# Three moves in the instruction order of a differential-attention layer

## What was changed

TensorE: the transposition of the new weights moves from behind the first half of the key transposes to a place ahead of the mean squares, and the prompt scores move from ahead of the transposes of the prompt weights to behind them. VectorE: the copy of the prompt output moves ahead of the copies of the past weights. The order in which each PSUM area is filled stays as it was.

```diff
 # b_tensor, in each period
         if p.scored:
             duo_scores(*p.scored)
+        if p.valued:
+            new_weights(*p.valued)
         if p.norm:
             mean_squares(*p.norm)
         if p.unit:
             past_keys(*p.unit, 0)
-        if p.valued:
-            new_weights(*p.valued)
         if p.slot == 0:
             multiply_new_x(pe, k, s0, u0, 1)
...
         if p.unit:
             past_keys(*p.unit, 1)
-            prompt_scores(*p.unit)
         if p.before:
             prompt_weights(*p.before)
+        if p.unit:
+            prompt_scores(*p.unit)
         if p.valued:
             duo_values(*p.valued)
 # b_vector, in each period
         if p.slot_before is not None:
             slot_result(p.slot_before)
+        if p.two_before:
+            prompt_out(*p.two_before)
         if p.valued:
             past_weights(*p.valued)
-        if p.two_before:
-            prompt_out(*p.two_before)
```

## The program it belongs to

```python
def diff_attn_prompt(q, k, v, lam):          # causal, blocks of 128 queries, 8 heads x 2 maps
    s = einsum('bqhcd,bkhcd->bhcqk', qblk, k) * scale
    p = softmax(where(mask, s, -inf))
    w = p[:, :, 0] - lam * p[:, :, 1]
    return einsum('bhqk,bkhe->bqhe', w, v)

def diff_attn_sample(q, k, v, k_past, v_past, lam):   # 1024 past tokens in 8 pages of each of 8 sequences
    p = softmax(concat([q k_past^T, mask(q k^T)]) * scale)
    w = p[:, :, 0] - lam * p[:, :, 1]
    return w[..., :n_past] v_past + w[..., n_past:] v

out = (rms_norm(o) * (1 - lam_init) * silu(gate)) @ out_w
```

## Baseline

| | |
|---|---|
| median of 3 runs | 1607.71 us (1606.78 to 1609.25) |
| the profiled execution | 1609.25 us, span 1607.5 us |
| TensorE matmuls (PE) busy | 1449.2 us, 90% |
| weight loads (PEld) | 1317.7 us, 82% |
| VectorE (DVE) | 1010.8 us, 63% |
| ScalarE (ACT) | 719.2 us, 45% |
| GpSimd (POOL) | 604.3 us, 38% |
| mean granted TensorE clock | 0.927 |
| chain that ended last | PE 54%, DVE 26%, ACT 6%, issue 6%, SPq 3%, DMA 2% |

### One profiled run, no edit

How to read it: one execution, slowest core, us unless ns; L and a number is a source line. 1 busy time by engine, 2 the same in 40 slices (tenths; PEclk the granted TensorE clock), 3 DMA queues, 4 the chain that set the end, 5 groups by cost and what they waited for, 6 DMA issues and landing times.

```text
span 1607.5 us, 33454 instructions
## 1 busy us (share of the span) xinstructions
PE 1449.2 (90%) x12546; PEld 1317.7 (82%) x12546; DVE 1010.8 (63%) x2168; ACT 719.2 (45%) x1399; POOL 604.3 (38%) x722
## 2 busy tenths in 40 slices
PE   5999879999999987959899999999998789899985
PEld 4998779888888875749789888988987689799875
DVE  4467571456655666565748778877977454646756
ACT  1567242443444343412525455454644322367732
POOL 2465433222222210125424435444544445346631
PEclk6999879999999998969779999999999699899998
DMA  3322132667667666523122324323333132223221
GB/s 116 85 71 83 56 103 85 202 211 216 204 194 234 187 208 199 152 79 84 40 80 56 107 57 122 106 69 110 106 104 88 43 95 88 92 58 85 70 70 56
DMA packets 282536, 179.71 MB, mean 112 GB/s; under 512 B 18906, under 2 KB 280826, under 8 KB 282376
## 3 DMA queue, kind: packets, MB, share of 16 engines
q1 hardware_dynamic: 282376, 177.58, 37.5%
HBM read 160.67 MB, written 16.86 MB: 110 GB/s over the span
## 4 chain that ended last, share of the span: by engine, by line
PE 54%; DVE 26%; ACT 6%; issue 6%; SPq 3%; DMA 2%; POOL 1%; ACTq 0%; DVEq 0%; POOLq 0%
PE proj L197 7%; PE proj L1752 7%; PE proj_lo L1752 6%; PE proj_lo L197 6%; PE proj L985 4%; PE proj_lo L985 3%; DVE conv L2242 3%; PE r L996 3%; PE x L1080 2%; DVE rms L1418 2%; DVE m L2271 1%; DVE st L2341 1%; DVE m L2287 1%; POOL w_low L172 1%; PE s L1008 1%
## 5 line engine op out<-in xcount | busy, mean ns | idle before, releaser
L172 POOL TENSOR_TENSOR w_low<-w_raw,w_high 128x256 fp32r<-128x256 f32 x608 | 520.0, 886 | 882.3 <-ACT w_high L163 882.3
L163 ACT ACTIVATE w_high<-w_raw 128x1024 fp32r<-128x1024 f32 x152 | 160.4, 1055 | 140.0 <-PE proj_lo L1752 52.2
L1752 PE MATMUL proj<-xh,w_high 128*128 128x288 f32 x440 | 137.7, 313 | 0.0
L1752 PE MATMUL proj<-xl,w_high 128*128 128x288 f32 x440 | 132.9, 302 | 0.0
L1752 PE MATMUL proj<-xh,w_low 128*128 128x288 f32 x440 | 132.4, 301 | 0.0
L1752 PE MATMUL proj_lo<-xh,w_high 128*128 128x256 f32 x440 | 128.8, 293 | 0.0
L1752 PE MATMUL proj_lo<-xl,w_high 128*128 128x256 f32 x440 | 125.6, 285 | 0.0
L1752 PE MATMUL proj_lo<-xh,w_low 128*128 128x256 f32 x440 | 124.5, 283 | 0.0
L1752 PEld LDWEIGHTS proj_lo<-xh,w_high 128*128 128x128 f32 x440 | 84.8, 193 | 11.7 <-issue 11.7
L1752 PEld LDWEIGHTS proj<-xh,w_high 128*128 128x128 f32 x440 | 86.0, 196 | 2.6 <-issue 1.5
L1752 PEld LDWEIGHTS proj<-xh,w_low 128*128 128x128 f32 x440 | 85.9, 195 | 0.0
(11 more groups left out here) (477 smaller groups left out, 4401.2 us busy)
## 6 DMA issues: line engine op xcount, KB each, us to landing
k_pages<-in_cache_k SPq DMA_DIRECT2D x256, 128.0 KB, 2.6
v_pages<-in_cache_v SPq DMA_DIRECT2D x256, 128.0 KB, 2.3
w_raw<-in_c_in_w SPq DMA_DIRECT2D x48, 512.0 KB, 3.9
w_raw<-in_a_in_w SPq DMA_DIRECT2D x32, 512.0 KB, 4.0
w_raw<-in_b_in_w SPq DMA_DIRECT2D x32, 512.0 KB, 4.3
w_raw<-in_a_out_w SPq DMA_DIRECT2D x16, 512.0 KB, 3.9
st<-in_state_ssd_h SPq DMA_DIRECT2D x16, 512.0 KB, 4.8
out_ssd_h_sample<-st SPq DMA_DIRECT2D x16, 512.0 KB, 6.1
```

The costliest lines, as they stand in the source:

```text
L163: act.activation(k.wh[par][:], k.raw[par][:], ACT.Copy).then_inc(k.sem["w_hi"], 1)
L172: step = pool.tensor_tensor(k.wl[par][:, tiles, :], k.raw[par][:, tiles, :], k.wh[par][:, tiles, :], ALU.subtract)
L1752: mm = pe.matmul(out, w[par][:, i, :], x[:, i, cols], start=first and opens and i == 0 and n == 0, stop=last and i == KT - 1 and n == 2, s ...
```

## A guess before measuring

The prediction took TensorE, nearly back to back in program order, to bound the attention layer. Moved waits of 9 and 14 us sum to 23, less 3 for key-page waits: 1607.7 + 20 = 1628 us, range 1615 to 1637.

## Measured

The kernel now needs 1.7% more time.

| | before | after |
|---|---|---|
| median | 1608.48 us (1606.78 to 1611.06, 4 runs) | 1635.77 us (1633.18 to 1638.23, 4 runs) |
| ratio | | 1.0171, 95% interval 1.0155 to 1.0186 |
| span of the profiled execution | 1607.5 us | 1630.4 us |
| its attention layer, first start of its projection to last start of its output matmul | 229.0 to 724.2: 495.2 us | 226.2 to 745.6: 519.4 us |

A forecast was written before the change was run, and what follows sets the result against it.

The forecast's parts named there:

- TensorE runs nearly back to back: Attention layer: TensorE works in program order, so every wait before its instructions lengthens the layer unless a later wait absorbs it.
- The first two moves: Key transposes wait for past weights copied later, new weights' transposition hidden inside: 0.6 us in each of 15 odd periods, 9 us.
- The swap, put at 14 us: Prompt weights' transposes wait for ScalarE's third key copy, which the scores covered: about 0.45 us in 31 periods, 14 us.
- The forecast's own two waits: TensorE idle until ScalarE's third key copy ends: 0.27 us (odd) and 0.49 us (even), plus about 0.1 us for release.
- The 3 us taken off: Deducted from the 23 us sum, because some falls where TensorE later waits anyway for key pages.
- The strongest rival: Periods end on VectorE's normalisation and page loads, undelayed; x released earlier shortens duo scores' wait: about 1605 us; faster 0.05.

## Afterwards

### Why the prediction was right, and where its terms were off

The forecast was 1628 us, 20 us slower, within 1615 to 1637; measured were 1635.77 us, 27.3 us slower. The direction and the main mechanism held, and the size was short by a quarter.

**The main cause.** The swap of the prompt weights' transposes with the prompt scores. The transposes write the PSUM bank that ScalarE's third key copy reads; the scores, which need no such bank, used to run while that copy ended. Behind the swap in most periods TensorE idles 0.56 to 0.58 us (even) or 0.34 us (odd), and it waits 19.2 us in all for this copy in the profiled execution, where it was 0.6 us before; 5.3 us of waits that the scores had for the past softmax are gone in return. With the swap alone the kernel took 1621.65 us (13.7 us more, interval 10.3 to 18.0) and its attention layer 16.6 us more. That ScalarE's copy is what holds TensorE is shown by making it dearer: with one more copy of the same block ahead of it the kernel with the swap took 1639.22 us, 17.6 us more, and the kernel without the swap only 5.1 us more.

**That TensorE runs nearly back to back, so that a wait lengthens the layer at once: right, nearly everywhere.** The layer grew from 495.2 to 519.4 us, while TensorE's busy time in it stayed at 449.2 and 450.95 us. The Trainium skill, page "PSUM — Partial Sum Buffer", section "Engine vs sequencer instructions", states that matmuls start and complete in program order and that the queues of ScalarE and VectorE are strictly first in, first out. By that rule an instruction that is ready stands still behind one that waits, and the trace agrees on both engines: the scores start at 503.81, behind transposes that had waited 0.56 us, and VectorE's copies of the past weights start at 509.56 us, behind a copy that it had waited 3.05 us to begin.

**The first two moves, put at 9 us: near in size, and wrong in nearly half of the periods on what holds TensorE.** The prediction had the key transposes wait for the past weights, which VectorE now copies later, and the early transposition of the new weights hidden inside that wait. With both moves and no swap the kernel took 6.8 us more (ratio 1.0046). But the transposition isn't harmless: moved alone it cost 8.7 us, and VectorE's order alone 8.2 us. Both hold up the same key transposes, and the later of the two waits is what counts: at n = 1 they start 0.66 us later with the transposition alone, and 0.83 us later with VectorE's order alone and with both. In periods with mean squares (n = 3 and 7) that matmul covers VectorE's delay (0.23 and 0.10 us are left), and there it is the transposition that costs: 0.62 us at n = 3, and 0.71 us at n = 7, where VectorE first finishes a gate projection before it copies the prompt output. In the full change it is 1.12 us at n = 7, as there the swap makes that gate later.

**The swap, put at 14 us: right in kind, short in the even periods.** It puts TensorE 17.2 us behind in the layer, and the kernel with the swap alone took 13.7 us more. The forecast's own two waits average 0.48 us, and not the 0.45 it took, which would be 15 us over 31 periods. For odd periods 0.37 us was forecast, and 0.38 to 0.39 us was measured. For even periods it was 0.59 us, and TensorE fell behind by 0.61 to 0.63 us in half of them and 0.81 us in the others. A consequence was left out: the later scores make ScalarE's softmax later, and behind it the squares and the gate's tanh. At n = 7 VectorE waits for that tanh ahead of its copies of the past weights, and with the swap alone the key transposes start 0.3 us late (1.17 us behind the start of the mean squares, and 0.86 before), though the mean squares themselves are on time (0.45 us behind the start of the prompt output in both).

**The 3 us taken off because TensorE later waits for key pages anyway: near in size, by luck.** The waits for pages fell from 5.0 to 3.8 us, and 0.2 us of that lies ahead of the first edit, so they gave back about 1 us. TensorE falls 24.9 us behind from the place where the edits begin to the last period's prompt output, though between two periods of the last pair of heads 1.3 us of it is given back, and up to the end of the layer another 2 us. Those 2 us are no wait taken up: the last past values, 64 matmuls, took 3.60 us in the kernel before, where the granted clock was 0.50, and 1.93 us after the change. The traces of all seven changed kernels have 1.93 us there, and catch up 1.8 to 2.2 us, whether they were 5 or 30 us late.

**What stays open.** The timed difference is 27.3 us, that of the profiled spans 22.9 us and of the layer 24.2 us. The changed kernel's profiled execution is a short one: its span is 1630.4 us, and those of its ten other executions on record are 1631.5 to 1638.4 us, with a median of 1634.4. Stretches where nothing was edited differ by 1 to 4 us between profiled executions, in part by the granted clock, which in one stretch of the layer was 1.00 before and 0.72 after. How much of the timed 27.3 us is of that kind was not settled, nor why the timed costs of the swap and of the two moves, each alone, sum to 20.5 us only, where in the traces TensorE falls 17.2 and 7.4 us behind with them, and 24.9 us with the full change.

**The strongest rival, that the normalisation and the page loads take the waits up: wrong.** This is the wait of the duo scores for the bank x, 18.8 us in both traces. The normalisation ahead of it on VectorE stands behind a copy of TensorE's own past values, which are late by the same amount: in all seven places TensorE starts again the same time behind them before and after (7.73, 7.88 or 13.76 us). The page loads gave back about 1 us.

### What to carry to other kernels

On an engine that is full and works in order, ask of each instruction which buffer it must find free, and put those whose buffer is still being read behind others that are ready: here 0.5 to 1.1 us of scores per period in the right place hid a copy that otherwise cost 14 to 17 us over 31 periods. Two waits in front of the same transposes cost no more than the longer of the two, not their sum (8.2 and 8.7 us alone, 6.8 us together), so cost a change of order by the instruction that is held up, and not move by move. Compare start times of the same instruction in two traces period by period: a lag that grows in the same place each time shows where to look for the cause, where totals of a whole run move by several us for other reasons. Check also that a time given back later is a wait taken up, and not a stretch of other granted clock.

### What the runs showed of the hardware

Two ScalarE copies of 128x512 from the same bank, 0.60 and 0.59 us long in their rows, start 0.49 us apart (518.78 and 519.27 in the kernel with the swap and the dearer copy), so that the further copy costs 0.49 us.

Behind the layer's first wait for key pages (2.72 us before) the granted clock differs from one profiled execution to the next. The stretch from 285 to 290 us, in the kernel before and with the full change (columns as in the first two fences):

```profile
285.00:290.00 5.00, 3.27 (x26) 3.28 (x27) 1.52 (x5) 1.37 (x5) 0.00 (x0) 1.00 0.81 260
```
```profile
285.00:290.00 5.00, 5.00 (x31) 5.00 (x30) 1.52 (x5) 0.01 (x1) 0.00 (x0) 0.72 0.92 283
```

TensorE lost about 1.3 us there against the kernel before. The drop doesn't come from the edits: the stretch lies ahead of the first instruction that a change of order moves. It had 0.69 with the new weights' transposition alone and 0.67 with the swap alone, and 1.00 with VectorE's order alone and with both moves. From the first key transposes behind the wait to the next ones TensorE took 4.12 or 4.13 us in three of the eight traces, and 5.66 to 5.68 us in the other five.

At the end of the layer it was the other way round. Both executions have a wait of 8.57 us there, and behind it a granted clock of 0.50, the lower of the clock's two levels. In the kernel before it still was 0.50 from 704 to 708 us; after the change it was 0.86 from 727 to 731 us. The last past values, first before and then after:

```profile
705.08 3.60 PE L1080 MATMUL x<-v_pages,w_sample 128*8 128x128 f32 x64 [0.36 <-DVE w_sample L1350]
```
```profile
728.50 1.93 PE L1080 MATMUL x<-v_pages,w_sample 128*8 128x128 f32 x64 [0.36 <-DVE w_sample L1351]
```
